# A new order of work in a five-engine kernel: gates, output products, modulation steps and hyena's inverse tiles

## The chip, the cores and the metric

The kernel runs on one core of one Trainium2 chip. The time is the time of one execution on the device, in microseconds (us). A core has five engines that run programs of their own: TensorE (PE, matrix products, with its weight loads shown apart as PEld), VectorE (DVE), ScalarE (ACT), GpSimd (POOL) and SyncE (SP). SP here only issues DMA transfers. TensorE has two clock levels, 1.2 and 2.4 GHz; the granted clock in the profile is 0.50 at the lower and 1.00 at the higher.

## The reference

Two layer blocks are computed in one launch, for 256 tokens of width 1024 and 256 tokens of context. The first block mixes three branches and sends the result through 32 experts; the second has a latent attention and 16 experts, then a hyena mixer and 16 experts. Each is steered by six vectors (shift, scale and gate, twice) that a large product makes out of a condition c, called the modulation. Cut to what the change touches:

```python
def hybrid_layer(x, xc, c, ...):
    sh1, sc1, g1, sh2, sc2, g2 = split(silu(c) @ w_mod + b_mod, 6)      # modulation
    p = (_rms(x) * norm1_w * (1 + sc1) + sh1) @ w_in                     # projections
    yb = latent_attention(q, k, v, kc, vc)                               # 8 heads, softmax
    o, _ = hgrn_bidir(p[OFF_C:OFF_G], pc, lb, ctx_out)                   # gated scan, both ways
    x = x + g1 * (concat([ya, yb, yc]) @ w_out)
    return x + g2 * hier_moe(h2, ...)                                    # 32 experts, 2 for a token

def forget_gate(zf, lb):                                                 # gates of the scan
    log_f = logaddexp(log(lb), log1p(-lb) + log_sigmoid(zf))
    return (1 - lb) * sigmoid(-zf), log_f

def mla_mixer(h, ...):
    lat = h @ w_down
    q = rms(lat[:Q_LORA]) @ w_uq
    kv = rms(lat[Q_LORA:Q_LORA + KV_LORA]) @ w_ukv
    q_nope, k_nope = rms(q_nope), rms(k_nope)                            # then softmax(q k) v
    return o @ w_o

def hyena_mixer(h, ...):
    for o, gate in enumerate((x1, x2)):
        z = gate * irfft(rfft(z) * rfft(filter[o]))                      # products with Fourier tables
    return z @ w_out
```

## The kernel before

Everything is written out by hand in `build`: one function for each engine (`sync_program`, `tensor_program`, `vector_program`, `scalar_program`, `pool_program`). An engine runs its instructions strictly in the order in which its function writes them, so that order, and waits on semaphores by named events (`t.wait_ge(*at("probs", n))`, signalled by `done`), set what runs when. A wait holds up all that stands behind it on the same engine.

The stages, with their place in the span: modulation and projections up to about 142; the first attention, 16 jobs (head, half of the tokens), 142 to 228; the scan (HGRN) to 290; scanned rows and output products `w_out` to 326; routing and expert head to 352; 32 experts to 865; latent attention (MLA) 870 to 1023; 16 experts ("two0") to 1157; hyena 1159 to 1350; 16 experts ("two1") to the end.

**Weights.** SP loads them into a ring of six slots of 2 MB (`SLOTS`, `load`), strictly in order; a load waits until the load six places earlier is `spent` by TensorE. For the latent attention the order is mla_down, uq, ukv, then the twelve loads of a modulation and mla_o.

**Banks.** TensorE's results go to eight banks of 128 x 512 values. `take` hands out banks 0 to 6 in rotation (a bank must be drained by its reader before it is taken again); bank 7 belongs to the modulation and other side work (`hold(7)`).

**Modulation.** `modulation` is a generator in each engine's program, and one `step()` (or `next(behind)`) runs one piece of it at the place where it is written. On TensorE a step is sixteen records of 32 x 512 at L681, with one slot of weights, and four steps make a group. On VectorE each fourth step adds the bias of its group (L1367). GpSimd then stores the sums and only behind that loads the bias of the next group, four DMAs. The latent attention holds the three groups of "mod_two0": a step behind each of mla_down, uq and ukv, and nine in the attention loop (all jobs with n % 4 != 3).

**First attention.** In job n, TensorE turns the probabilities over (L580), runs the values of a head in every second job, a modulation step, and the scores of job n + 2. VectorE finds the maxima, the reciprocal of the sum and scales the probabilities (`over_sum`, L1255). `gate_inputs(n)` puts the gates of the scan among the jobs: at n = 0 the lower bound (a subtraction, L1773, a reciprocal of 128 x 512, L1775, and three small steps), with ScalarE's Exp and the Abs, Exp and Ln of the gates at n = 0 to 2; at n = 3 two `stt` on the logarithms (L1259), at n = 4 and 5 two additions (L1790) and two multiplications (L1794).

**Scanned rows.** For each half of the tokens and each parity of heads, TensorE makes a bank of scanned rows out of narrow products (64 columns); behind the two parities of a half stand `early(0, i)`, the products of `w_out` over six of eight parts; behind all of them the other column half.

**Expert heads.** `stay_busy(n)` runs n products on the unused bank 7 (L746) while VectorE chooses experts.

**Latent attention.** VectorE behind ukv's products: `weighed("qn_c")` (L1255), sums of squares of k (L1262), scaling of k (L2005), `weighed("kn_c")`; TensorE turns over q (`qn_c`) and k (`kn_c`, L580) and then makes the scores.

**Hyena.** For each of two orders, the inverse transform has two halves hv of four tiles each, one bank a tile. For each of four frequency parts f4 VectorE makes a product (L2077 to L2080); TensorE multiplies it with the table `back`. VectorE drains the tiles with the gate (L2086), after all products of both halves.

## Time and profile before

| | us |
|---|---|
| median of three runs | 1487.9 (1485.04 to 1492.44) |
| the profiled run | 1487.25 |
| its span | 1485.4 |
| TensorE busy | 1315.9 (89%) |
| TensorE weight loads | 668.8 (45%) |
| VectorE busy | 560.9 (38%) |
| ScalarE busy | 275.6 (19%) |
| GpSimd busy | 157.6 (11%) |
| mean granted clock | 0.952 |

The span runs from the first to the last instruction of the profiled run. Busy shares are means over stages with different limits. In the timeline a row gives the start, the time, the engine, the line in the code, the operation, what it writes and reads, its shape and the number of records, and in brackets the idle time ahead of it and what ended that. One product of two four-byte operands shows as two records on TensorE.

### The profile page before, as it was taken

What the parts mean: (1) busy time and instruction counts of PE and PEld (TensorE: products, weight loads), DVE (VectorE), ACT (ScalarE), POOL (GpSimd) and SP (SyncE); (2) the same over time, 40 slices, a digit from 0 to 9 for tenths busy, and PEclk for the clock granted to TensorE, in tenths of its full rate; (3) what the DMA queues carried; (4) which work ended last, traced back from release to release, by engine and by line L of the source; (5) the groups of instructions that cost most, each with busy time, mean ns of one, the idle gap of its engine ahead of it and who ended that gap; (6) DMA issues with size and microseconds to landing.
All of it is one profiled execution on the core that took longest, in us unless ns stands there. A gap on an engine that the chain in (4) does not pass through costs nothing.

```text
span 1485.4 us, 15234 instructions
## 1 busy us (share of the span) xinstructions
PE 1315.9 (89%) x6222; PEld 668.8 (45%) x6222; DVE 560.9 (38%) x1251; ACT 275.6 (19%) x581; POOL 157.6 (11%) x193
## 2 busy tenths in 40 slices
PE   4999798899799999898899967799998799889987
PEld 1455235646333334333334333346333687556332
DVE  1364544624333232332332244424223443544223
ACT  2201632103011011001011023323111212203110
POOL 0000100003001101011010123110112000000112
PEclk9999899889899999999999988999999899999999
DMA  9935794728979999999999793995897910584995
GB/s 366 411 150 228 290 385 187 281 116 316 411 328 419 426 426 426 428 417 388 393 422 428 309 361 151 369 406 208 362 426 303 380 42 1 171 370 157 419 428 208
DMA packets 48588, 472.12 MB, mean 318 GB/s; under 512 B 11644, under 2 KB 11919, under 8 KB 21272
## 3 DMA queue, kind: packets, MB, share of 16 engines
q1 hardware_dynamic: 33080, 430.79, 70.6%
q0 software_dynamic: 14224, 36.29, 7.0%
q10 hardware_dynamic: 1200, 3.90, 0.7%
q8 instruction: 54, 0.88, 0.2%
q14 instruction: 30, 0.25, 0.0%
HBM read 466.42 MB, written 29.96 MB: 334 GB/s over the span
## 4 chain that ended last, share of the span: by engine, by line
PE 64%; DMA 18%; DVE 11%; ACT 3%; issue 2%; POOL 1%; SPq 0%; DVEq 0%; POOLq 0%; ACTq 0%
PE bank L575 26%; PE bank L806 17%; DMA weights<-in_up_one 11%; PE bank L842 7%; PE bank L976 5%; PE bank L580 4%; DMA work<-h_two,slot_ids 3%; PE bank L681 3%; DMA weights<-in_mod_one_cols 2%; PE bank L985 2%; PE bank L746 1%; POOL x L2468 1%; ACT work L2113 1%; DVE work L2078 1%; DVE work L1256 1%
## 5 line engine op out<-in xcount | busy, mean ns | idle before, releaser
L806 PE MATMUL bank<-weights,work 128*64 128x512 f32 x1408 | 334.2, 601 | 11.5 <-DMA weights<-in_up_one 11.5
L806 PEld LDWEIGHTS bank<-weights,work 128*64 128x64 f32 x1408 | 110.4, 138 | 213.0 <-issue 194.2
L842 PE MATMUL bank<-weights,work 128*64 128x512 f32 x704 | 162.7, 612 | 12.6 <-ACT work L2215 12.3
L575 PE MATMUL bank<-work 64*128 64x128 f32 (+9 forms) x808 | 113.4, 300 | 7.2 <-DVE work L1865 4.3
L580 PE MATMUL bank<-ident,work 128*128 128x128 f32 x558 | 88.0, 295 | 34.9 <-DVE work L1255 20.1
L580 PEld LDWEIGHTS bank<-ident,work 128*128 128x128 f32 x558 | 65.7, 150 | 81.4 <-DVE work L1255 30.2
L842 PEld LDWEIGHTS bank<-weights,work 128*64 128x64 f32 x704 | 53.9, 141 | 105.8 <-issue 105.8
L1259 DVE SCALAR_TENSOR_TENSOR work<-bank,work,gates_row 128x512 f32<-128x512 f32 x64 | 48.0, 750 | 123.5 <-PE bank L842 123.3
L1574 DVE TENSOR_TENSOR work<-bank,work 128x512 f32<-128x512 f32 x16 | 11.1, 691 | 215.2 <-PE bank L806 215.2
L575 PEld LDWEIGHTS bank<-work 128*64 128x64 f32 (+2 forms) x808 | 67.3, 163 | 54.7 <-issue 31.3
L2204 ACT ACTIVATE work<-bank 128x512 f32<-128x512 f32 (+1 forms) x32 | 15.7, 490 | 396.1 <-PE bank L806 396.1
L575 PE MATMUL bank<-h_cols,weights 128*128 128x256 f32 x384 | 83.1, 379 | 1.4 <-DVE work L2054 1.4
L575 PEld LDWEIGHTS bank<-h_cols,weights 128*128 128x128 f32 x384 | 72.9, 190 | 11.6 <-issue 1.8
L575 PE MATMUL bank<-weights,h_cols 128*128 128x512 f32 (+1 forms) x160 | 73.9, 615 | 2.0 <-DVE spare L1912 1.3
L976 PE MATMUL bank<-weights,h_cols 128*128 128x512 f32 x160 | 71.7, 605 | 0.0
L575 PE MATMUL bank<-weights,work 128*128 128x512 f32 (+1 forms) x152 | 66.4, 592 | 3.7 <-DVE work L1943 3.7
L2113 ACT ACTIVATE work<-bank,affine 128x128 f32<-128x128 f32 (+1 forms) x132 | 50.0, 459 | 98.6 <-PE bank L580 94.8
L681 PE MATMUL bank<-weights,c_rep 128*32 128x512 f32 x448 | 56.9, 628 | 0.0
L575 PE MATMUL bank<-spare,work 128*128 128x256 f32 (+1 forms) x160 | 41.8, 402 | 10.5 <-DVE spare L1413 7.0
L1256 DVE TENSOR_SCALAR work<-bank,affine 128x128 f32<-128x128 f32 (+1 forms) x132 | 45.4, 406 | 11.5 <-PE bank L580 8.3
L575 PEld LDWEIGHTS bank<-weights,h_cols 128*128 128x128 f32 x160 | 31.3, 201 | 36.6 <-issue 35.3
L976 PEld LDWEIGHTS bank<-weights,h_cols 128*128 128x128 f32 x160 | 30.8, 194 | 37.5 <-issue 37.1
(305 smaller groups left out, 1412.1 us busy)
## 6 DMA issues: line engine op xcount, KB each, us to landing
weights<-in_gate_one SPq DMA_DIRECT2D x32, 2048.0 KB, 16.6
weights<-in_up_one SPq DMA_DIRECT2D x32, 2048.0 KB, 18.3
weights<-in_down_one SPq DMA_DIRECT2D x32, 2048.0 KB, 15.0
weights<-in_mod_two_cols SPq DMA_DIRECT2D x24, 2048.0 KB, 12.0
weights<-in_both_two SPq DMA_DIRECT2D x24, 2048.0 KB, 17.5
weights<-in_mod_one_cols SPq DMA_DIRECT2D x12, 2048.0 KB, 18.9
weights<-in_down_two SPq DMA_DIRECT2D x12, 2048.0 KB, 17.9
weights<-in_hy_in_cols SPq DMA_DIRECT2D x6, 2048.0 KB, 21.4
```

What stands on the lines that cost most here:

```text
L575: made = nc.tensor.matmul(out_ap, l, r, start=start and n == 0, stop=stop and n == len(pairs) - 1, skip_group_check=loose)
L580: return nc.tensor.transpose(out_ap, in_ap, ident[0:in_ap.shape[0], 0:in_ap.shape[0]])
L681: made = nc.tensor.matmul(banks[7][32 * j:32 * j + 32, :], rep[:, k0 + k, :], ws[:, k, j * BANK:(j + 1) * BANK], start=k0 + k == 0, stop=k ...
L746: nc.tensor.matmul(banks[7][:, 0:P], ident[:, :], ident[:, :], start=True, stop=True, skip_group_check=True)
L806: made = nc.tensor.matmul(b[halves64[c], 0:width], cols[c][:, k, :], ws[:, k, :], start=k == 0, stop=k == KD - 1, skip_group_check=True)
L842: made = nc.tensor.matmul(b[halves64[c], :], m["act_cols"][j][:, ft, halves64[c]], wd[c][:, ft, hs], start=ft == 0, stop=ft == n_ft - 1, s ...
L976: made = nc.tensor.matmul(b[:, :], h_cols[:, k, i * P:(i + 1) * P], ws[:, k, :], start=k == 0, stop=k == KD - 1)
L985: made = nc.tensor.matmul(b[:, 0:hi - lo], ctx_cols[:, k, i * P:(i + 1) * P], ws[:, k, lo - c0:hi - c0], start=k == 0, stop=k == KD - 1)
L1256: return nc.vector.tensor_scalar(out_ap, p, s1, s2, op0, op1)
L1259: return nc.vector.scalar_tensor_tensor(out=out_ap, in0=p, scalar=s, in1=q, op0=op0, op1=op1)
L2113: made = act(dst[:, k0 + k, :], bv[:, k, :], ACT.Identity, scale=affine[:, n, 1, k0 + k:k0 + k + 1], bias=affine[:, n, 0, k0 + k:k0 + k + 1])
L2204: act(m["gated"][pr % 2], bank_of["gate", layer, pr][:, 0:ff], ACT.Silu).then_inc(*done(A, ("silu", layer, pr)))
```

## The change

Five moves, with the arithmetic unchanged:

- The gates of the scan for n = 0 to 3 leave the first attention and stand among the projections, on VectorE and ScalarE. Those for n = 4 and 5 stay.
- The products of `w_out` are cut in pieces of two to four parts and stand behind each narrow group of scanned rows; one piece, four parts, stands last.
- `stay_busy` runs 14 products instead of 20, and 4 instead of 5, in all three expert heads.
- In the latent attention the twelve steps of the modulation are placed 2 behind mla_down, 1 behind uq, 5 behind ukv and 4 in the loop (n % 3 == 2), on TensorE and VectorE. GpSimd's and SP's programs stay as they are.
- In hyena two inverse tiles share a bank, and VectorE drains them two at a time.

```diff
@@ -746,7 +746,7 @@
                     holder[7] = None
-                stay_busy(20)
+                stay_busy(14)
                 b = take("ranks", layer)
@@ -781,7 +781,7 @@
                                      ).then_inc(*done(T, ("filled", "back", layer, half, i)))
-                stay_busy(5)
+                stay_busy(4)
                 t.wait_ge(*at("hot", layer, 0))
@@ -1088,7 +1088,8 @@
             t.wait_ge(*at("drained", "values", 7))
             t.wait_ge(*at("drained", "ya"))
-            early = lambda c0, i: mixed("w_out", mix_cols, c0, i, 0, 6)
+            pieces = iter([(0, 0, 0, 3), (0, 0, 3, 6), (0, 1, 0, 3), (0, 1, 3, 6),
+                           (BANK, 0, 0, 2), (BANK, 0, 2, 4), (BANK, 0, 4, 6), (BANK, 1, 0, 2), (BANK, 1, 2, 6)])
             for i in range(TT):
@@ -1103,10 +1104,10 @@
                                                   scan_state[d][state_at[d, i][0] % 2][halves64[par], pair, :]) for d in range(2)],
                                         start=False)
-                    made.then_inc(*done(T, ("filled", "scanned", i, par)))
-                early(0, i)
-            for i in range(TT):
-                early(BANK, i)
+                        if pair:
+                            made.then_inc(*done(T, ("filled", "scanned", i, par)))
+                        mixed("w_out", mix_cols, *next(pieces))
+            mixed("w_out", mix_cols, *next(pieces))
             t.wait_ge(*at("o_gated", 1))
@@ -1124,6 +1125,7 @@
                 t.wait_ge(*at("drained", "cols", 2, k0))
             product_rows("mla_down", h_cols, KD, 448, step)
+            step()
             t.wait_ge(*at("lat_scaled"))
@@ -1133,6 +1135,8 @@
             t.wait_ge(*at("drained", "ckv_c", 0))
             product_rows("ukv", ckv_c, 1, 2048, step)
+            for _ in range(4):
+                step()
             t.wait_ge(*at("q_nope", 1))
@@ -1173,7 +1177,7 @@
                 if i == 0 and h:
                     values2(h - 1)
-                if n % 4 != 3:
+                if n % 3 == 2:
                     step()
@@ -1223,12 +1227,15 @@
                                  ).then_inc(*done(T, ("filled", "spectrum", o, hv, f4)))
                 for hv in range(2):
-                    outs = [take("back_time", o, hv, dt) for dt in range(4)]
+                    pairs_ = [take("back_time", o, hv, dt) for dt in (0, 2)]
+                    for dt in (1, 3):
+                        bank_of["back_time", o, hv, dt] = pairs_[dt // 2]
                     for f4 in range(4):
                         t.wait_ge(*at("product", o, hv, f4))
                         for dt in range(4):
-                            made = products(outs[dt][:, 0:TOKENS], [(prod[hv][f4][:, dt * P:(dt + 1) * P], back[:, f4, :])],
-                                            start=f4 == 0, stop=f4 == 3)
+                            made = products(pairs_[dt // 2][:, dt % 2 * TOKENS:(dt % 2 + 1) * TOKENS],
+                                            [(prod[hv][f4][:, dt * P:(dt + 1) * P], back[:, f4, :])],
+                                            start=f4 == 0 and dt % 2 == 0, stop=f4 == 3, loose=True)
                             if f4 == 3:
@@ -1764,13 +1771,14 @@
                 elif c0 == 4 * BANK:
                     with_bias("mod_one", 1)
-
-
-            def gate_inputs(n):
-                if n == 0:
+                    v.wait_ge(*at("log_one"))
+                    for k in range(2):
+                        stt(logs[k], zs[k], 0.0, logs[k], ALU.min, ALU.subtract).then_inc(*done(V, *([("least",)] if k else [])))
+                if c0 == 0:
                     v.wait_ge(*at("bounds"))
-                    v.wait_ge(*at("filled", "ya"))
+                    v.wait_ge(*at("filled", "cols", 0, 6))
                     tt(lb[0], bounds_in, bounds_in, ALU.subtract).then_inc(*done(V, ("bounds_less",)))
+                elif c0 == BANK:
                     v.wait_ge(*at("bounds_exp"))
@@ -1779,11 +1787,10 @@
                     own()
                     ts(lb[1], lb[0], -1.0, 1.0, ALU.mult, ALU.add).then_inc(*done(V, ("bound",)))
-                elif n == 3:
-                    v.wait_ge(*at("log_one"))
-                    for k in range(2):
-                        stt(logs[k], zs[k], 0.0, logs[k], ALU.min, ALU.subtract).then_inc(*done(V, *([("least",)] if k else [])))
-                elif n == 4:
+
+
+            def gate_inputs(n):
+                if n == 4:
                     v.wait_ge(*at("log_bound"))
@@ -1944,6 +1951,7 @@
             copy_out("mla_down", lat, 448)
+            step()
             v.wait_ge(*at("lat_squares"))
@@ -1987,6 +1995,8 @@
                    ).then_inc(*done(V, ("q_nope", i)))
             copy_out("ukv", kv2, 2048)
+            for _ in range(4):
+                step()
@@ -2027,7 +2037,7 @@
                 if i == 0 and h:
                     values2(h - 1)
-                if n % 4 != 3:
+                if n % 3 == 2:
                     step()
@@ -2080,11 +2090,11 @@
                            ).then_inc(*done(V, ("product", o, hv, part)))
                 for hv in range(2):
-                    for dt in range(4):
-                        gate_u = u[:, o * 8 + hv * 4 + dt, :]
-                        v.wait_ge(*at("filled", "back_time", o, hv, dt))
-                        tt(gate_u, bank_of["back_time", o, hv, dt][:, 0:TOKENS], gate_u, ALU.mult
-                           ).then_inc(*done(V, ("drained", "back_time", o, hv, dt)))
+                    for dt in (0, 2):
+                        gate_u = u[:, o * 8 + hv * 4 + dt:o * 8 + hv * 4 + dt + 2, :]
+                        v.wait_ge(*at("filled", "back_time", o, hv, dt + 1))
+                        tt(gate_u, pairs_of(("back_time", o, hv, dt)), gate_u, ALU.mult
+                           ).then_inc(*done(V, ("drained", "back_time", o, hv, dt), ("drained", "back_time", o, hv, dt + 1)))
             residual("hy_out", "mod_two1", "two1")
@@ -2283,29 +2293,33 @@
                     for i in range(TT):
                         root("gelu", i, of=small[:, 20:24])
+                    s.wait_ge(*at("bounds_less"))
+                    act(lb[0], lb[0], ACT.Exp).then_inc(*done(A, ("bounds_exp",)))
                 elif c0 in (2 * BANK, 3 * BANK):
                     root("qk", c0 // BANK - 2, of=small[:, 8:18])
                     root("k_ctx", c0 // BANK - 2, of=small[:, 8:10])
-            copied(("ya",), mix_cols[:, 0:2, :])
-
-
-            def gate_inputs(n):
-                if n == 0:
-                    s.wait_ge(*at("bounds_less"))
-                    act(lb[0], lb[0], ACT.Exp).then_inc(*done(A, ("bounds_exp",)))
+                if c0 == 3 * BANK:
+                    s.wait_ge(*at("drained", "chunk_mix", 1))
+                    s.wait_ge(*at("filled", "cols", CTX_NORM, 6))
+                    for i in range(TT):
+                        s.wait_ge(*at("drained", "proj", c0, i))
+                        s.wait_ge(*at("drained", "ctx_proj", c0, i))
+                    own()
                     for k in range(2):
                         act(logs[k], zs[k], ACT.Abs).then_inc(*done(A))
-                elif n == 1:
                     own()
                     for k in range(2):
                         act(logs[k], logs[k], ACT.Exp, scale=-1.0).then_inc(*done(A))
-                elif n == 2:
                     own()
                     for k in range(2):
                         act(logs[k], logs[k], ACT.Ln, bias=1.0).then_inc(*done(A, *([("log_one",)] if k else [])))
                     s.wait_ge(*at("bound"))
                     act(lb[2], lb[1], ACT.Ln).then_inc(*done(A, ("log_bound",)))
-                elif n == 4:
+            copied(("ya",), mix_cols[:, 0:2, :])
+
+
+            def gate_inputs(n):
+                if n == 4:
                     s.wait_ge(*at("least"))
                     for k in range(2):
                         act(zs[k], zs[k], ACT.Sigmoid, scale=-1.0).then_inc(*done(A, *([("sigmoid",)] if k else [])))
```

On VectorE, in the first attention (rows of before): from the scaling of job 0's probabilities (`work,small 128x512`) to that of job 1's; `h_rows` holds the lower bound.

```order
L1255 TENSOR_SCALAR work<-work,small 128x512
L1773 TENSOR_TENSOR h_rows<-spare 128x512
L1775 RECIPROCAL h_rows<-h_rows 128x512
L1777 TENSOR_TENSOR h_rows<-h_rows 128x512
L1779 TENSOR_TENSOR h_rows<-h_rows 128x512
L1256 TENSOR_SCALAR h_rows<-h_rows 128x512
L1265 TENSOR_REDUCE small<-bank 128x1
L1255 TENSOR_SCALAR small<-small 128x1
L1805 RECIPROCAL small<-small 128x1
L1255 TENSOR_SCALAR work<-work,small 128x512
```

The same engine after the change, from the last projection to job 1's scaling (L1266 is the line that was L1259, L1262 was L1255):

```order
L1755 COPY work<-bank 128x512 x2
L1710 TENSOR_TENSOR spare<-bank,spare 128x512
L1266 SCALAR_TENSOR_TENSOR work<-work 128x1024 x2
L1804 COPY work<-bank 128x512
L1807 COPY work<-bank 128x512 x2
L1272 TENSOR_REDUCE small<-bank 128x1
L1262 TENSOR_SCALAR small<-small 128x1
L1272 TENSOR_REDUCE small<-bank 128x1
L1262 TENSOR_SCALAR small<-small 128x1
L1812 RECIPROCAL small<-small 128x1
L1262 TENSOR_SCALAR work<-work,small 128x512
L1272 TENSOR_REDUCE small<-bank 128x1
```

The five rows on the lower bound are gone between the two scalings, and the two operations on logarithms now stand ahead of the attention's first copies.

On TensorE, in the latent attention, from mla_down's products to the first scores (the difference; L681 is the modulation, L580 the turning over of q and k):

```order
 L575 MATMUL bank<-weights,h_cols 128x448 x16
-L681 MATMUL bank<-weights,c_rep 32x512 x8
+L681 MATMUL bank<-weights,c_rep 32x512 x16
 L580 MATMUL bank<-ident,work 128x128 x8
 L575 MATMUL bank<-weights,work 128x512 x12
 L681 MATMUL bank<-weights,c_rep 32x512 x8
 L575 MATMUL bank<-weights,work 128x512 x8
-L681 MATMUL bank<-weights,c_rep 32x512 x8
+L681 MATMUL bank<-weights,c_rep 32x512 x40
 L580 MATMUL bank<-ident,work 128x128 x40
```

One more step stands behind mla_down and four more ahead of the turning over; these five are gone from the loop behind.

On TensorE, in hyena's second inverse transform, where the first half's last part meets the second half's first (before, with bank numbers; `spare` holds factors of the first half, `filter_out` of the second):

```order
L575 MATMUL bank5<-weights1,spare 128x256
L575 MATMUL bank6<-weights1,spare 128x256
L575 MATMUL bank0<-weights1,spare 128x256
L575 MATMUL bank1<-weights1,spare 128x256
L575 MATMUL bank2<-weights1,filter_out 128x256
L575 MATMUL bank3<-weights1,filter_out 128x256
L575 MATMUL bank4<-weights1,filter_out 128x256
L575 MATMUL bank5<-weights1,filter_out 128x256
```

The same place after the change:

```order
L575 MATMUL bank2<-weights1,spare 128x256 x2
L575 MATMUL bank3<-weights1,spare 128x256 x2
L575 MATMUL bank4<-weights1,filter_out 128x256 x2
L575 MATMUL bank5<-weights1,filter_out 128x256 x2
```

Before, the second half's fourth tile needs bank 5, which holds a tile of the first half; now each half has two banks, and all four are different.

## Rows read from the trace of the kernel before

**Rows 1.** The chain of waits that ended last, share of the span by engine.

```profile
PE 64%; DMA 18%; DVE 11%; ACT 3%; issue 2%; POOL 1%; SPq 0%; DVEq 0%; POOLq 0%; ACTq 0%
```

**Rows 2.** Timeline, TensorE, first attention: start, time, operation, [idle before, what ended it].

```profile
155.82 1.11 PE L580 MATMUL bank<-ident,work 128*128 128x128 f32 x4 [4.98 <-DVE work L1255]
156.87 3.26 PE L681 MATMUL bank<-weights,c_rep 128*32 128x512 f32 x16
...
169.55 0.87 PE L580 MATMUL bank<-ident,work 128*128 128x128 f32 x4 [1.36 <-DVE work L1255]
170.35 3.37 PE L575 MATMUL bank<-work 128*64 128x256 f32 x8
...
185.81 1.94 PE L575 MATMUL bank<-work 128*64 128x256 f32 x8
187.68 1.92 PE L681 MATMUL bank<-weights,c_rep 128*32 128x512 f32 x16
```

**Rows 3.** Timeline, VectorE and ScalarE: end of projections, and job 3 of the attention.

```profile
142.24 0.69 DVE L1797 COPY work<-bank 128x512 f32<-128x512 f32 x1 [3.48 <-PE bank L580]
...
165.75 2.36 DVE L1259 SCALAR_TENSOR_TENSOR work<-work 128x1024 f32<-128x1024 f32 x2 [0.28 <-ACT work L2305]
...
140.93 0.39 ACT L2279 ACTIVATE work<-bank 128x256 f32<-128x256 f32 x1 [9.94 <-PE bank L985]
```

**Rows 4.** Windows: length, busy time (records) by engine, granted clock, DMA share, GB/s.

```profile
290.00:300.00 10.00, 10.00 (x29) 7.18 (x30) 3.05 (x9) 0.20 (x1) 0.00 (x0) 0.52 1.00 395
306.00:314.00 8.00, 8.00 (x16) 4.06 (x16) 2.76 (x8) 0.20 (x1) 0.00 (x0) 0.57 0.00 2
306.00:330.00 24.00, 23.31 (x54) 10.94 (x54) 3.55 (x10) 0.89 (x3) 0.00 (x0) 0.86 0.00 1
```

**Rows 5.** Timeline, TensorE, scanned rows and first output products.

```profile
296.42 6.96 PE L575 MATMUL bank<-weights,h_cols 128*128 128x512 f32 x12
...
307.35 18.62 PE L575 MATMUL bank<-weights,h_cols 128*128 128x512 f32 x36
```

**Rows 6.** Timeline, TensorE and VectorE, head of the 32 experts.

```profile
340.27 6.34 PE L746 MATMUL bank<-ident 128*128 128x128 f32 x40
...
345.28 0.23 DVE L1489 TENSOR_TENSOR work<-small 128x64 f32<-128x64 f32 x1
```

**Rows 7.** Timeline, TensorE, latent attention up to its scores.

```profile
894.74 1.54 PE L580 MATMUL bank<-ident,work 128*128 128x128 f32 x6 [3.63 <-DVE work L1255]
...
922.88 2.55 PE L681 MATMUL bank<-weights,c_rep 128*32 128x512 f32 x16
...
934.42 4.49 PE L580 MATMUL bank<-ident,work 128*128 128x128 f32 x24 [7.09 <-DVE work L2005]
```

**Rows 8.** Timeline, VectorE, latent attention.

```profile
926.49 1.75 DVE L1255 TENSOR_SCALAR work<-bank,spare 128x256 f32<-128x256 f32 x4 [3.88 <-PE bank L580]
...
964.17 0.69 DVE L1367 TENSOR_TENSOR spare<-bank,spare 128x512 f32<-128x512 f32 x1 [4.33 <-DMA spare<-in_ada_b]
```

**Rows 9.** Timeline, GpSimd: store of a group and bias loads, twice.

```profile
947.09 0.60 POOL L166 DMA_DIRECT2D mod_two<-spare  x1 [14.94 <-DVE spare L1367]
953.86 1.97 POOL L166 DMA_DIRECT2D spare<-in_ada_b  x4 [6.17 <-DMA mod_two<-spare]
...
141.01 1.98 POOL L166 DMA_DIRECT2D spare<-in_b_mod  x4 [1.37 <-DMA mod_one<-spare]
```

**Rows 10.** SP's issues from 922 on, KB each, and three loads' median us to landing.

```profile
922.98 0.33 SPq L166 DMA_DIRECT2D weights<-in_mod_two_cols  x1
...
weights<-in_mod_two_cols SPq DMA_DIRECT2D x3, 2048.0 KB, 11.9
```

**Rows 11.** Timeline, TensorE, hyena's inverse transforms.

```profile
1263.91 7.07 PE L575 MATMUL bank<-weights,spare 128*128 128x256 f32 x32
1274.91 7.10 PE L575 MATMUL bank<-weights,filter_out 128*128 128x256 f32 x24 [3.92 <-DVE work L2086]
...
1310.18 6.97 PE L575 MATMUL bank<-weights,filter_out 128*128 128x256 f32 x24 [3.92 <-DVE work L2086]
```

## The prediction

> **What bounds the kernel now.** I read the chain of waits first. TensorE holds 64% of the path, DMA 18%, VectorE 11% [rows 1]. So the path runs through TensorE's order of work, with stretches in which it stands for VectorE or a transfer. Then I read the timeline of TensorE where the change moves something, and for each idle time the engine that ended it. The profiled run took 1487.25 us, 0.65 below the median of the three timed runs (1487.9); its span is 1485.4, so 1.85 us lie around it. My sum is made on the span; the sum itself, being a difference, is then taken from both.
>
> **Gates among projections.** In the first attention VectorE is the engine that TensorE waits for: 4.98 us ahead of job 1's transposes and 1.36 ahead of job 4's, each time for VectorE's scaling of the probabilities (L1255) [rows 2]. Ahead of that scaling stands the work of gate_inputs: in job 0 the reciprocal and four small steps around it, in job 3 two operations on the logarithms. All of it moves into the projections. TensorE also loses its clock behind these holes: sixteen modulation products take 3.26 us in job 1 and 1.92 later, eight products with the values take 3.37 in job 4 and 1.94 later [rows 2]. The sum: 4.98 + 1.36 + (3.26 - 1.92) + (3.37 - 1.94) = 9.1, and the transposes of the two jobs, 1.11 and 0.87 at low clock, give some 0.6 more: **9.7 us**. I bound it by 8 (job 4's hole stays in part, since the reductions and job 5's own additions remain) and 10.5. In the projections TensorE is dense and both other engines stand: ScalarE idles 9.94 us before its copy at 140.93, VectorE 3.48 before its copy at 142.24 [rows 3]. VectorE's two operations on logarithms took 2.36 us together [rows 3] and start at about 138.8, so they end ahead of that copy. ScalarE's block is two each of Abs, Exp and Ln, one small Ln and the table loads between them; I take it to fit into the 9.94. The cost is nothing, with 0 to 1.3 us as its bound, if the block ends late and these copies with it. The reciprocal goes into an earlier hole of VectorE among the projections. The weight stream keeps up: no idle time of TensorE in this loop was ended by a DMA.
>
> **Output products among scanned rows.** The stretch of 36.0 us has two half-clock spells. From 290 to 300 the mean granted clock is 0.52, from 306 to 314 it is 0.57 [rows 4], between the two levels 1.2 and 2.4 GHz. At full clock these would be 10 x 0.48 = 4.8 and 8 x 0.43 = 3.4 us shorter, though TensorE is never idle in them; ahead of each drop ran narrow products (64 columns), and full clock is seen again in the wide ones that begin at 296.42 and 307.35 [rows 5]. With wide products behind each narrow group there is no run of narrow ones left. I take the second spell as gone (3.4) and the first as shorter by the time by which the wide products come earlier, 5.5 us less some 2 us of narrow work between them, at half pay: 1.8. Together **5.2 us**, bounds 2.5 (the first spell stays and a short second one too) and 7. VectorE's chain behind the last scanned half stays hidden under the six wide products left behind it, which take over 5 us.
>
> **Fewer idle products.** In the first expert head the twenty products of stay_busy take 6.34 us [rows 6], so six fewer are 1.9; but the ranks wait for VectorE's last choice, ready at 345.51 [rows 6], where the idle products end at 346.5. Gain 0.8, with 0.2 for the short fill behind: **1.0 us**. The later two heads end their fill just when the choice is ready; I take 0 there, and up to 0.8 each as a bound.
>
> **Two inverse tiles a bank.** In each of hyena's two inverse transforms TensorE stands 3.92 us for VectorE's drain (L2086) [rows 11]: the second half needs banks that only come free when VectorE has made all eight products. Behind the hole the clock falls: 24 matmul records in 7.10 us where 32 took 7.07 before it [rows 11]. With two banks a half, the second half starts at once; its four factors are ready 2.1 us apart and its end follows VectorE's last by one group of products. Per transform 3.92 + (7.10 - 7.07 x 24/32 = 1.8) less 0.4 for waiting on the last factor = 5.35; two make **10.7 us**, bounds 9.5 and 11.
>
> **Modulation in the latent attention.** Here the change adds a wait. Eight steps, not three, stand ahead of the attention loop. The one behind mla_down is free: TensorE idles 3.63 us there [rows 7], and the fill may keep the clock up, worth -1 (0 to -1.8). The four behind ukv are not, for two reasons.
> First, weights. SP issues in order, and the load of step 6 waits for ukv's slot: it goes out at 922.98, when ukv's last products are done, and the next two right behind; their median time to landing is 11.9 us [rows 10]. So step 7 has its weights at about 935.2, and at 4.9 us for 2 MB in a full stream (some 426 GB/s) step 6 at 930.3 and step 8 at 940.1; TensorE, in order, comes to qn_c's transposes at about 942 instead of 925.4.
> Second, the bias. VectorE's eighth step adds the bias of group 1, and this is loaded by GpSimd only after group 0 is stored. Before, this store went out at 947.09, the bias DMAs at 953.86, and VectorE got on at 964.17 after standing 4.33 [rows 8, 9]: 6.8 + 10.3 us. GpSimd is free for the store at 947.09 - 14.94 = 932.15 [rows 9]; group 0 is added at about 926. So the bias lands at 932.15 + 17.1 = 949.2. Behind that step VectorE has the scaling of qn_c (926.49 before [rows 8]), the sums of squares, k's scaling and kn_c; TensorE waits for them already now, 7.09 us [rows 7]. All move from 926.5 to 949.9: **+23 us**. What the loop gives back: five of nine steps leave it, 5 x 1.92 [rows 2] = 9.6, and 4.33 of VectorE's standing goes, which is partly the same time; some jobs then wait for the softmax instead: **-9**. Net 23 - 9 - 1 = **+13**, bounds +7 and +16.
> The Trainium skill (DMA: Bandwidth & Descriptors, section "Anatomy of one DMA — SWDGE (gpsimd) path") gives such a DMA about 2.0 us plus its bytes at 436 GB/s, so the store and the bias would take some 4 us (an estimate from that page), and the part would come to +7. This trace agrees with it where the queues are nearly empty (the first rival's row) and not in the weight stream.
>
> **Sum:** -9.7 - 5.2 - 1.0 - 10.7 + 13 = -13.6. The 1485.4 becomes 1471.8, the run 1473.7, and beside the median about **1474 us**. The gains ahead of the 32 experts (15.9) pass through the weight stream, since its slots wait for TensorE: the DMA share is 0.00 from 306 to 330 [rows 4].
>
> **Rivals.**
> 1. The bias comes quickly. With queues nearly empty GpSimd waited 1.37 us for the store [rows 9], not 6.17. With a bias as quick it is there before 940, and the weights of step 8 (940.1) decide: VectorE goes on at 943.6, +17 - 10 = +7, and the time is 1468. Against it: the weight stream that made 6.8 + 10.3 runs just there.
> 2. The moved steps are hidden altogether: weights and bias come in time, the stretch gains 10. 1487.9 - 26.6 - 10 = 1451. Against it: the load at 922.98.
> 3. The other side: the experts' weight stream ends when it ends. DMA has 18% of the path [rows 1], and if the stream, not TensorE, sets the end of the 32 experts, the 15.9 is swallowed; then +13 - 10.7 = +2.3, 1490. It decides once more than 13.6 of the 15.9 is lost. Against it: the stream's restart depends on TensorE's releases [rows 4].
> 4. Fewer idle products let the clock fall in the expert heads. The first head's 6.34 us for 40 records [rows 6] are partly at half clock; if each of the three heads runs as many products again slowly, at some 2.7 us each (an estimate from that row, 6.34 less 3.6), that is 8 us, 1482. Against it: only six products are taken away, and VectorE's choice is what the head waits for.
>
> **How the numbers follow.** The forecast has a chance of 0.70, its own range 1467 to 1481 from the bounds (the gate part 1.7, scanned rows 2.7, hyena 1.2, attention 6, not all on one side). Rival 1 gets 0.10, rival 2 0.05, rival 3 0.08, rival 4 0.07. The range of 8 in 10 takes in rivals 1 and 4 and leaves out 2 and 3: 1463 to 1484. A measurement of this kernel tells about 0.5% (7.4 us) from no change, so faster is below 1480.5: nearly all of the forecast and rivals 1 and 2, 0.80; within it rivals 3 and 4 and the upper end, 0.17; slower 0.03.
>
> **What would show it.** Gates: no idle time ended by VectorE ahead of jobs 1 and 4, the loop shorter by nearly 10. Scanned rows: one spell of half clock, not two. Hyena: no wait on L2086 between the halves. Latent attention: VectorE standing for the bias (a DMA from in_ada_b) right ahead of qn_c, TensorE idle for weights in modulation's line L681 and for kn_c, near 20 us more ahead of the first scores, and a loop shorter by 9. The prediction is wrong if that wait isn't there, if the 32 experts end no earlier than before, or if the granted clock in the heads drops.

## The result, and the profile after the change

The changed kernel took 1481.4 us in the median of 20 runs, the kernel before 1489.5 in as many beside it: a ratio of 0.9949, with an interval of 0.9930 to 0.9968. That is 7.6 us less (4.8 to 10.4). The forecast was 13.6 us less. The direction was right; the size was little more than half of what was forecast.

The profiled run of after took 1489.8 us, 8 us more than the median of its kernel; the one of before lay 2 us under its own. The two spans can therefore not be subtracted, and the comparison goes stage by stage. The profiled run of e6 was the slowest of its ten, over 1.5% above the fastest, with 10 us lost in the scan, so only its two attentions are read. One correction to the description ahead of the prediction: the modulation in the latent attention is that of "mod_two1", the one in the first attention and the scan "mod_two0"; nothing else in it changes.

The page of after, with its span, busy times and the chain's shares [rows 1]:

```profile
span 1487.9 us, 15144 instructions
PE 1310.2 (88%) x6180; PEld 669.3 (45%) x6180; DVE 560.9 (38%) x1243; ACT 278.3 (19%) x583; POOL 157.5 (11%) x193
PE 65%; DMA 18%; DVE 10%; ACT 2%; POOL 2%; issue 2%; SPq 0%; DVEq 0%; POOLq 0%; ACTq 0%
```

The shares are as before. The stages are not. The table gives the time between the starts of the same rows in the two timelines of TensorE.

| stage | before | after | difference | forecast |
|---|---|---|---|---|
| first attention, job 0 to job 15 | 75.65 | 74.78 | -0.9 | -9.7 |
| scan and scanned rows, job 15 to the end of the early output products | 102.87 | 98.90 | -4.0 | -5.2 |
| first expert head, fill to ranks | 6.18 | 5.28 | -0.9 | -0.8 |
| latent attention, first turning over to the end of its output products | 143.15 | 161.91 | +18.8 | +13 |
| second head, fill to ranks | 4.65 | 5.88 | +1.2 | 0 |
| hyena, first inverse product to the last output product's transposes | 68.53 | 58.59 | -9.9 | -10.7 |

Three stages came out near the forecast: scanned rows, first head and hyena. The first two of them owe this to luck, as the experiments show below. Three did not: the first attention, the latent attention and, by 1.2 us, the second head.

**First attention.** TensorE's timeline of after, answering [rows 2]:

```profile
151.78 0.65 PE L580 MATMUL bank<-ident,work 128*128 128x128 f32 x4
152.37 1.92 PE L681 MATMUL bank<-weights,c_rep 128*32 128x512 f32 x16
...
200.22 1.12 PE L580 MATMUL bank<-ident,work 128*128 128x128 f32 x4 [8.09 <-DVE work L1262]
201.26 3.67 PE L575 MATMUL bank<-work 128*64 128x256 f32 x8
```

The hole ahead of job 1 is gone, and its modulation step takes 1.92 us, not 3.26. But ahead of job 9 stands a new hole of 8.09 us, with half clock behind it. It names VectorE, so VectorE's row comes next:

```profile
198.09 0.69 DVE L1374 TENSOR_TENSOR spare<-bank,spare 128x512 f32<-128x512 f32 x1 [10.39 <-DMA spare<-in_ada_b]
```

VectorE adds the bias of a group and stood 10.39 us for its transfer. In the kernel before, the same sum stood 3.45 us, for TensorE's step:

```profile
200.17 0.69 DVE L1367 TENSOR_TENSOR spare<-bank,spare 128x512 f32<-128x512 f32 x1 [3.45 <-PE bank L681]
```

GpSimd's timeline of after shows when the bias was issued:

```profile
167.71 0.58 POOL L166 DMA_DIRECT2D mod_one<-spare  x1 [23.69 <-DVE spare L1374]
173.89 0.76 POOL L166 DMA_DIRECT2D affine<-mod_one  x1 [5.60 <-DMA mod_one<-spare]
174.65 1.09 POOL L166 DMA_DIRECT2D gates_row<-mod_one  x2
175.72 2.01 POOL L166 DMA_DIRECT2D spare<-in_ada_b  x4
```

The bias (`in_ada_b`) goes out behind a store and three other loads, and 22.4 us after its issue VectorE had it. In the kernel before, the same loads were issued at 184.38, and VectorE had them 15.8 us later at the latest. The transfers by themselves, from issue to landing (KB each, median us), before and after:

```profile
spare<-in_ada_b POOLq DMA_DIRECT2D x4, 64.0 KB, 9.4
```

```profile
spare<-in_ada_b POOLq DMA_DIRECT2D x4, 64.0 KB, 15.5
```

The Trainium skill (DMA: Bandwidth & Descriptors, section "Anatomy of one DMA — SWDGE (gpsimd) path") puts such a transfer at some 2 us plus its bytes, 2.2 us for 64 KB (an estimate from that page). The trace does not agree here: beside the weight stream, with three loads ahead, the median took seven times that.

**Scanned rows.** Windows of after, answering [rows 4] (bounds, length, busy times by engine with records, granted clock, DMA share, GB/s):

```profile
288.00:300.00 12.00, 11.09 (x30) 6.38 (x30) 2.40 (x5) 0.00 (x0) 0.00 (x0) 0.62 0.79 304
306.00:314.00 8.00, 8.00 (x31) 4.62 (x29) 2.38 (x8) 0.21 (x1) 0.00 (x0) 1.00 0.02 8
```

The second spell of half clock is gone, as foretold: 1.00 where 0.57 stood. The first is still there (0.62 over its 12 us).

**Latent attention.** TensorE's timeline, answering [rows 7], and behind it the loop's first jobs:

```profile
889.56 0.88 PE L580 MATMUL bank<-ident,work 128*128 128x128 f32 x6 [1.92 <-DVE work L1262]
...
925.02 3.45 PE L681 MATMUL bank<-weights,c_rep 128*32 128x512 f32 x16 [2.37 <-DMA weights<-in_mod_two_cols]
929.92 1.92 PE L681 MATMUL bank<-weights,c_rep 128*32 128x512 f32 x16 [1.44 <-DMA weights<-in_mod_two_cols]
934.82 3.02 PE L681 MATMUL bank<-weights,c_rep 128*32 128x512 f32 x16 [2.98 <-DMA weights<-in_mod_two_cols]
...
951.08 5.21 PE L580 MATMUL bank<-ident,work 128*128 128x128 f32 x24 [10.80 <-DVE work L2015]
...
970.14 3.35 PE L681 MATMUL bank<-weights,c_rep 128*32 128x512 f32 x16
```

Three waits for weights, one for VectorE, and a loop that begins at half clock (3.35 us for a step that takes 1.92 at full clock). VectorE's row, answering [rows 8], and GpSimd's, answering [rows 9]:

```profile
943.38 0.69 DVE L1374 TENSOR_TENSOR spare<-bank,spare 128x512 f32<-128x512 f32 x1 [22.79 <-DMA spare<-in_ada_b]
```

```profile
926.66 0.60 POOL L166 DMA_DIRECT2D mod_two<-spare  x1
932.26 1.98 POOL L166 DMA_DIRECT2D spare<-in_ada_b  x4 [5.00 <-DMA mod_two<-spare]
```

The bias chain is the foretold one: GpSimd free of q, 5.6 us for the store, 11.1 for the bias (6.8 and 10.3 were taken).

**Hyena**, answering [rows 11]: no wait of 3.92 us is left, and the second transform waits 0.46 for a product.

```profile
1283.02 5.34 PE L575 MATMUL bank<-weights,filter_out 128*128 128x256 f32 x24
...
1313.07 6.01 PE L575 MATMUL bank<-weights,filter_out 128*128 128x256 f32 x24 [0.46 <-DVE filter_out L2090]
```

### The profile page after: what moved, and what is told of

It reads as the page before. It is cut to its first block, busy times and chain, and to the rows that moved or that the text cites. A ratio compares the mean times of both kernels' runs of the same rounds, so it can differ in the third digit from the quotient of the medians.

```text
span 1487.9 us, 15144 instructions
## 1 busy us (share of the span) xinstructions
PE 1310.2 (88%) x6180; PEld 669.3 (45%) x6180; DVE 560.9 (38%) x1243; ACT 278.3 (19%) x583; POOL 157.5 (11%) x193
## 4 chain that ended last, share of the span: by engine, by line
PE 65%; DMA 18%; DVE 10%; ACT 2%; POOL 2%; issue 2%; SPq 0%; DVEq 0%; POOLq 0%; ACTq 0%
PE bank L575 26%; PE bank L806 18%; DMA weights<-in_up_one 8%; PE bank L842 8%; PE bank L976 5%; PE bank L580 4%; DMA work<-h_two,slot_ids 3%; PE bank L681 2%; DMA spare<-in_ada_b 2%; DMA weights<-in_mod_one_cols 2%; PE bank L985 2%; DMA work<-filter_nyquist 1%; POOL x L2482 1%; ACT work L2123 1%; DVE work L1263 1%
## 5 line engine op out<-in xcount | busy, mean ns | idle before, releaser
L806 PEld LDWEIGHTS bank<-weights,work 128*64 128x64 f32 x1408 | 114.4, 139 | 210.0 <-issue 189.7
L575 PE MATMUL bank<-work 64*128 64x128 f32 (+9 forms) x808 | 118.1, 314 | 7.0 <-DVE work L1872 3.8
L580 PE MATMUL bank<-ident,work 128*128 128x128 f32 x558 | 88.7, 297 | 39.0 <-DVE work L1262 19.1
L580 PEld LDWEIGHTS bank<-ident,work 128*128 128x128 f32 x558 | 66.0, 151 | 86.8 <-issue 29.8
L842 PEld LDWEIGHTS bank<-weights,work 128*64 128x64 f32 x704 | 53.5, 140 | 104.8 <-issue 104.8
L575 PEld LDWEIGHTS bank<-work 128*64 128x64 f32 (+2 forms) x808 | 72.1, 174 | 50.8 <-issue 27.5
L1266 DVE SCALAR_TENSOR_TENSOR work<-bank,work,gates_row 128x512 f32<-128x512 f32 x64 | 48.0, 751 | 118.4 <-PE bank L842 118.2
L1581 DVE TENSOR_TENSOR work<-bank,work 128x512 f32<-128x512 f32 x16 | 11.1, 692 | 216.2 <-PE bank L806 216.2
L2214 ACT ACTIVATE work<-bank 128x512 f32<-128x512 f32 (+1 forms) x32 | 15.7, 491 | 393.9 <-PE bank L806 393.9
L575 PE MATMUL bank<-h_cols,weights 128*128 128x256 f32 x384 | 83.1, 379 | 1.3 <-DVE h_cols L1263 1.3
L575 PEld LDWEIGHTS bank<-h_cols,weights 128*128 128x128 f32 x384 | 72.9, 190 | 11.3 <-ACT h_cols L2123 1.5
L575 PE MATMUL bank<-weights,h_cols 128*128 128x512 f32 (+1 forms) x160 | 73.6, 606 | 2.0 <-DVE spare L1919 1.3
L575 PE MATMUL bank<-weights,work 128*128 128x512 f32 (+1 forms) x152 | 66.2, 590 | 3.8 <-DVE work L1950 3.7
L681 PE MATMUL bank<-weights,c_rep 128*32 128x512 f32 x448 | 59.2, 652 | 7.7 <-DMA weights<-in_mod_two_cols 6.8
L575 PE MATMUL bank<-spare,work 128*128 128x256 f32 (+1 forms) x160 | 42.5, 407 | 10.5 <-DVE spare L1420 7.0
L1263 DVE TENSOR_SCALAR work<-bank,affine 128x128 f32<-128x128 f32 (+1 forms) x132 | 45.4, 406 | 11.5 <-PE bank L580 8.4
L976 PEld LDWEIGHTS bank<-weights,h_cols 128*128 128x128 f32 x160 | 31.0, 195 | 37.7 <-issue 37.6
L575 PEld LDWEIGHTS bank<-weights,work 128*128 128x128 f32 x152 | 29.1, 196 | 36.0 <-issue 28.7
## 6 DMA issues: line engine op xcount, KB each, us to landing
weights<-in_gate_one SPq DMA_DIRECT2D x32, 2048.0 KB, 15.5
weights<-in_down_one SPq DMA_DIRECT2D x32, 2048.0 KB, 14.8
```

The lines of the kernel that those rows point to most:

```text
L575: made = nc.tensor.matmul(out_ap, l, r, start=start and n == 0, stop=stop and n == len(pairs) - 1, skip_group_check=loose)
L580: return nc.tensor.transpose(out_ap, in_ap, ident[0:in_ap.shape[0], 0:in_ap.shape[0]])
L681: made = nc.tensor.matmul(banks[7][32 * j:32 * j + 32, :], rep[:, k0 + k, :], ws[:, k, j * BANK:(j + 1) * BANK], start=k0 + k == 0, stop=k ...
L806: made = nc.tensor.matmul(b[halves64[c], 0:width], cols[c][:, k, :], ws[:, k, :], start=k == 0, stop=k == KD - 1, skip_group_check=True)
L842: made = nc.tensor.matmul(b[halves64[c], :], m["act_cols"][j][:, ft, halves64[c]], wd[c][:, ft, hs], start=ft == 0, stop=ft == n_ft - 1, s ...
L976: made = nc.tensor.matmul(b[:, :], h_cols[:, k, i * P:(i + 1) * P], ws[:, k, :], start=k == 0, stop=k == KD - 1)
```

## The experiments

Ratios are to the kernel before, run on the same chip beside each. One part of the change alone means the lines of the diff ahead that belong to it, in the kernel before. "The loop" is the time from job 0 to job 15 of the first attention (75.65 us before) or, in the latent attention, from the first scores to the end of its output products (75.4 before); "the stretch" of the latent attention is that of the table (143.15 before).

### The parts by themselves (e1, e3, e4, e9)

> The kernel before with one part of the change: the gates of n = 0 to 3 among the projections. Theory 1 (a bias takes the gain): VectorE frees job 1 and job 4 as foretold, but in job 8 it stands some 10 us for the bias of the next group (a DMA from in_ada_b), which GpSimd loads only behind a store and three other loads; TensorE then idles some 8 us ahead of job 9, and from job 0 to job 15 the loop takes 74 to 76 us, as before (75.7). Time within 0.3% of before. Theory 2 (the prediction's own account, with the gain lost later or in the spread of runs): no such wait, loop 66 us, 9 to 10 us less, 0.6 to 0.7% faster.

Measured: 0.9950 (0.9923 to 0.9977), 7.4 us less. Neither theory as written. The loop took 70.1 us. VectorE's sum stood hardly longer than before (3.45 us):

```profile
192.83 0.69 DVE L1367 TENSOR_TENSOR spare<-bank,spare 128x512 f32<-128x512 f32 x1 [4.47 <-PE bank L575]
```

The row names the scores (L575), for which this sum does not wait; the step that it needs had ended at 191.7, so the last 1.1 us were probably the bias, 16.7 us after its issue, but the trace does not name it. TensorE's hole ahead of job 9 is 2.17 us, against 1.14 before and 8.09 in after. So the gain of the gates is real, 7.4 (3.4 to 11.5) of 9.7, and what the bias takes from it differs from run to run. The gain does not all lie where it was foretold: in this run's trace the loop is 5.6 us shorter than before, and the stretch from job 15 to the end of the early output products 4.5 us (98.4 against 102.9).

> The kernel before with one part of the change: the modulation's steps moved in the latent attention. Theory 1 (bias behind the store, priced from the profile of after: first scores 23 us later, loop shorter by some 5 to 9, head at part clock): 14 to 19 us slower than before, 0.9 to 1.3%. The prediction's own price was 13 us. A rival (weights alone, the bias quick): 7 us. Theory of no cost: 10 us faster.

Measured: 1.0066 (1.0043 to 1.0090), 9.8 us more (6.4 to 13.4); the medians differ by 11.6. The profiled run, again above its median, has the stretch of the latent attention at 159.1 us against 143.2: the first scores came 26.1 us later than before, and the loop, here at full clock from its first job, took 65.2 us against 75.4.

> The kernel before with one part of the change: two inverse tiles a bank. Theory: both waits of 3.92 us on VectorE's drain gone, the stretch from the first inverse transform to the last output product 10 to 10.7 us shorter, 0.65 to 0.7% faster. Rival: the experts behind it take the gain back (their weights set the end), under 0.3%.

Measured: 0.9905 (0.9871 to 0.9938), 14 us less (9 to 19); 10.6 by the medians. The stretch took 59.5 us against 68.5 to 69.8 in the kernels without this part. Nothing behind it is seen to take it back. The run also had the bias's wait in the first attention, with the gates where they were before (19.3 us from issue to VectorE's sum, and a loop of 84.0 us), so this wait does not need the move of the gates:

```profile
206.01 0.69 DVE L1370 TENSOR_TENSOR spare<-bank,spare 128x512 f32<-128x512 f32 x1 [7.24 <-DMA spare<-in_ada_b]
```

> The kernel before with one part of the change: output products among the scanned rows. The prediction's term: 5.2 us (0.35%), second half-clock spell gone. Theory 3 (the half-clock spells around the scan move from run to run, so that one profile oversizes the term): from job 15 to the end of the stretch 98.4 us against 98.4 to 102.9 in the kernels without this part; gain 0 to 4.5, mean some 2 to 3 us, ratio 0.997 to 1.000.

Measured: 0.9974 (0.9950 to 0.9998), 3.9 us less (0.3 to 7.4). From job 15 to the end of the early output products the run took 98.2 us.

### The bias ahead of the store (e2, e6, e7), and the move undone (e5)

In GpSimd's program (cut), `bias_in` being the four bias loads:

```diff
                     yield
                     g.wait_ge(*at("drained", name, n))
+                    if n != groups[-1]:
+                        bias_in(*m, n + 1)
+                    elif ahead:
+                        bias_in(*ahead, ahead[4][0])
                     g.dma_start(stored[name][cols]...
                     g.wait_ge(*at("stored", name, n))
```

> The gates among projections, and in GpSimd's program the bias of the next group is loaded as soon as VectorE has added the last one, ahead of the store and of the loads of scales and gates; VectorE waits for the store of the last group before it writes the sums again. Theory 1: no wait for a bias in the first attention, loop 66 to 67 us, 9 us or more less than the kernel before (0.6%), and some 4 us more in the latent attention, where VectorE stood 4.33 us for a bias. Theory 2: no difference to the gates alone.

Measured: 0.9952 (0.9922 to 0.9982). The loop took 66.9 us, as theory 1 had it, and no wait for a bias is left. In all nine kernels that load the bias first it took 65.6 to 67.4 us, in the four with moved gates and the old order 68.5 to 74.8. But the time is that of the gates alone: a gain of some 3 us cannot be told here. The 4 us in the latent attention did not come: its loop took 75.0 us against 75.4, since VectorE, without the wait for the bias, stands 3.96 us for TensorE's step at the same place.

> The changed kernel with the modulation's steps of the latent attention put back where they stood before (1, 1, 1 and nine in the loop). Theory 1 (the move costs what the bias makes it cost, 13 to 19 us): first scores 23 us earlier behind ukv, 13 to 19 us faster than the changed kernel, ratio to before 0.982 to 0.986. Theory of the prediction's total with a cheap move (7 us): ratio 0.990. If the experts in front swallow the gains, no better than 0.993.

Measured: 0.9866 (0.9826 to 0.9906). Against the changed kernel, 0.9949 / 0.9866: the move costs 0.84%, 12 us (some 6 to 19 by the two intervals).

> The changed kernel, all its parts, and the bias of the next group loaded ahead of the store instead of behind it. Theory 1: no wait for a bias in the first attention; in the latent attention the bias is there some 5.5 us earlier, then the weights of the eighth step decide (TensorE through it at about 20 us behind ukv's products, as in after), so first scores 5 to 6 us earlier than in after, and some 4 to 8 us less in all where a run had a hole in the first attention: ratio to before 0.988 to 0.992. If weights alone decide: no difference in the latent attention.

Measured: 0.9913 (0.9881 to 0.9946), 3 us under the changed kernel by the medians and 5 by the ratios, within the intervals. In the latent attention theory 1 failed: the first scores stand 90.4 us behind its start, as in after (90.3; before 67.8). TensorE and VectorE of this run:

```profile
938.67 3.64 PE L681 MATMUL bank<-weights,c_rep 128*32 128x512 f32 x16 [6.39 <-DMA weights<-in_mod_two_cols]
...
951.42 5.28 PE L580 MATMUL bank<-ident,work 128*128 128x128 f32 x24 [6.96 <-DVE work L2017]
```

```profile
942.38 0.69 DVE L1376 TENSOR_TENSOR spare<-bank,spare 128x512 f32<-128x512 f32 x1 [21.35 <-PE bank L681]
```

VectorE stands nearly as long, but for TensorE's eighth step, which waits for its weights; that step ended 75.1 us behind the start, 71.0 in after. Why the weights came later here the runs do not show.

> The changed kernel without the move in the latent attention and with the bias ahead of the store. Theory 1: the first attention 66 to 67 us in every run, so 0 to 8 us less than without that (mean some 3), ratio 0.980 to 0.985. If the bias rarely decides once the move is undone: same as that kernel within 0.2%.

Measured: 0.9867 (0.9816 to 0.9917), no different from e5. Without the move the bias does not decide a time that can be told.

### Weights early, and both early (e13, e14)

In SP's program (cut), `behind` being the twelve loads of the modulation:

```diff
-            load(("uq", 0), a["uq_cols"][0])
-            load(("ukv", 0), a["mla_w_ukv_2"][0])
-            for _ in modulation_loads(*MODULATIONS[2]):
+            next(behind)
+            next(behind)
+            load(("uq", 0), a["uq_cols"][0])
+            next(behind)
+            load(("ukv", 0), a["mla_w_ukv_2"][0])
+            for _ in behind:
                 pass
```

> The changed kernel, and SP loads the first three pieces of the modulation ahead of the weights of uq and ukv, so that the pieces of steps 4 to 8 wait for slots that come free earlier. Theory 4 (two limits nearly level: the bias and the weights of the eighth step; either alone makes the move dear): no wait for weights behind ukv, TensorE at the turning over of q some 9 us earlier, but VectorE still stands for the bias as in after, first scores as in after within 2 us, time as after (ratio 0.993 to 0.997). Theory 5 (late weights alone): first scores 10 us earlier, ratio 0.988.

Measured: 0.9937 (0.9906 to 0.9968): as after. Theory 4. (This file's lines stand four lower: L685 is the modulation, L584 the turning over; VectorE's sum is at L1378.)

```profile
913.91 7.07 PE L685 MATMUL bank<-weights,c_rep 128*32 128x512 f32 x64 [0.92 <-DVE spare L1378]
920.91 1.97 PE L584 MATMUL bank<-ident,work 128*128 128x128 f32 x16
943.97 5.38 PE L584 MATMUL bank<-ident,work 128*128 128x128 f32 x24 [21.09 <-DVE work L2019]
```

```profile
936.26 0.69 DVE L1378 TENSOR_TENSOR spare<-bank,spare 128x512 f32<-128x512 f32 x1 [22.50 <-DMA spare<-in_ada_b]
```

All four steps run in a row, and the 10 us that TensorE wins by it (61.1 us from the start of the stretch to the turning over of q, 70.9 in after) it gives back waiting for VectorE, which waits for the bias. First scores: 90.4 us, a third time.

> As the last, and the bias of the next group is loaded ahead of the store and between the two halves of GpSimd's work on q, so some 14 us earlier than in after. Theory 4: only now VectorE goes on some 10 us earlier, the stretch from the start of the latent attention to the end of its loop takes 143 to 150 us against 162 in after and 143 in before, ratio to before 0.983 to 0.989. If the move costs something else (steps on TensorE's path ahead of the loop): 155 us or more.

Measured: 0.9879 (0.9830 to 0.9927). First scores at 80.2 us, the stretch 145.3 us against 162.

```profile
911.18 7.07 PE L685 MATMUL bank<-weights,c_rep 128*32 128x512 f32 x64 [0.92 <-DVE spare L1380]
...
931.50 5.12 PE L584 MATMUL bank<-ident,work 128*128 128x128 f32 x24 [11.35 <-DVE work L2021]
```

```profile
923.80 0.69 DVE L1380 TENSOR_TENSOR spare<-bank,spare 128x512 f32<-128x512 f32 x1 [12.76 <-DMA mod_two<-spare]
```

What VectorE waits for now is the store of group 0, issued behind the four bias loads: a third limit, some 10 us earlier than the other two. Of the 16.6 us that the stretch lost against after, 10.1 are the earlier first scores; the other 6.5 are the loop (65.1 us against 71.6), whose first jobs ran at full clock, as they did in e3 with both limits in place. By its time the move now costs nothing that can be told (0.9866 in e5 without it), and brings nothing.

### Steps where TensorE waits anyway (e8, e10, e15)

The move in another form: one step more behind mla_down (e8), and two (e10) or three (e15, with e13's order of loads) between the turning over of q and of k. All with the bias first and the other parts of the change. TensorE's lines of e10 (cut); the steps on VectorE move likewise:

```diff
             rows_to_cols("qn_c", ...)
+            for _ in range(2):
+                step()
             t.wait_ge(*at("k_nope", 1))
             rows_to_cols("kn_c", ...)
```

> As the last, and one step more of the modulation behind mla_down, where TensorE waits for VectorE, with eight steps in the loop instead of nine. Expected: the step is hidden behind the wait of 3.6 us, uq's first products at full clock, loop 1.9 us shorter: 2 to 3 us less than the last, ratio 0.979 to 0.983.

Measured: 0.9807 (0.9767 to 0.9846); the loop took 73.0 us against 75.0 in e7, first scores no later (71.0 and 70.9). By the ratios it is 9 us under e7, within the intervals; the trace accounts for 2.

> All parts but the move in the latent attention; the bias ahead of the store; one modulation step more behind mla_down, and two steps between the turning over of q and of k, where TensorE waits 7.1 us for VectorE; six steps stay in the loop. Theory (steps are free where TensorE waits and their weights have landed, dear where one of their weights or the bias is late): no later first scores, loop 3.8 us shorter than with one step moved, ratio 0.976 to 0.980. Rival (the second of the two waits for weights past the turning over of k): first scores 1 to 4 us later, same time as with one step.

Measured: 0.9801 (0.9767 to 0.9835). In the trace as expected: first scores at 66.9 us, loop 69.3, the stretch 136.2 against 143.9 in e8. By the times the two cannot be told apart.

> As the run with two steps ahead of the turning over of k, with three steps there, five in the loop, and the loads in the earlier order. Expected: all three hidden in the 7 us for which TensorE waits there, stretch from the start of the latent attention to the end of its loop 134 to 135 us against 136, time 1 to 2 us less, ratio 0.975 to 0.980. If three are one too many: first scores 1 to 2 us later and no gain.

Measured: 0.9770 (0.9727 to 0.9813), median 1455.3 us; stretch 133.8 us. Three steps fit and 1.87 us of the wait are left:

```profile
910.29 5.36 PE L685 MATMUL bank<-weights,c_rep 128*32 128x512 f32 x48
917.52 2.84 PE L584 MATMUL bank<-ident,work 128*128 128x128 f32 x24 [1.87 <-DVE work L2019]
```

This is the fastest by its ratio, some 1.8% under the changed kernel; e12 below is level with it.

### Scanned rows and idle products, taken out again (e11, e12)

> As the last, without the output products among the scanned rows. The prediction's term: 5.2 us slower than the last. Theory 3: 0 to 4 us slower, mean some 2.

Measured: 0.9795 (0.9763 to 0.9826), against 0.9801 with them: nothing. The stretch took 98.4 us without and 98.2 with. In the windows that hold the second spell, e11 first, then e10:

```profile
294.00:302.00 8.00, 8.00 (x21) 3.81 (x21) 2.76 (x8) 0.20 (x1) 0.00 (x0) 0.79 0.09 39
```

```profile
294.00:302.00 8.00, 8.00 (x31) 4.73 (x30) 3.05 (x9) 0.20 (x1) 0.00 (x0) 1.00 0.24 104
```

The part does take the spell away, but with the gates moved it cost only half as much: 0.79, not the 0.57 of [rows 4]. The stretch without this part took 101.9 to 102.9 us where the gates stood in the attention (before, e3, e4) and 98.4 to 98.5 where they had been moved (e1, e2, e11).

> As the run before the last, with 20 and 5 idle products in the expert heads as before the change. The prediction's term: 1.0 us slower, all in the first head (6.2 us from its first idle product to the ranks against 5.3), nothing in the later two. Rival (fewer idle products let the clock fall): the same or faster, with full clock in the ranks and gathers of the heads.

Measured: 0.9778 (0.9738 to 0.9819), median 1454.7: not slower. The head took 5.3 us with the full fill too. In e1, e2, e4 and e9, which also have the full fill, it took 5.3 to 5.4. Whether the fill costs anything depends on the clock in that run: forty records in e1's third head and in e12's,

```profile
1342.67 6.34 PE L746 MATMUL bank<-ident 128*128 128x128 f32 x40
```

```profile
1319.60 4.71 PE L746 MATMUL bank<-ident 128*128 128x128 f32 x40
```

and only the first outlasts VectorE's choice.

## Why the prediction was wrong in size

**Gates.** The holes ahead of jobs 1 and 4 closed, by the foretold amounts. The step that failed is its last one, "The weight stream keeps up: no idle time of TensorE in this loop was ended by a DMA": true of the kernel before, and the wrong question, since it put the bias at nothing. VectorE stands between: it waits for the bias, and TensorE for VectorE. This is the kind of chain that the prediction priced for the latent attention, in a second place. The room for the bias did not shrink: its issue and the step whose sum it joins both came 9 us earlier, 15.7 us apart before (184.38 to 200.1) and 15.4 in after (175.72 to 191.1). The transfer grew, from a median of 9.4 us to 15.5. In the 4 us ahead of its issue the DMA engines were half idle before, and busy in after (windows, before first; the last three figures are the granted clock, the DMA share and GB/s):

```profile
180.40:184.40 4.00, 4.00 (x21) 1.30 (x21) 3.28 (x6) 3.04 (x5) 1.86 (x4) 0.61 0.50 201
```

```profile
171.70:175.70 4.00, 4.00 (x22) 1.15 (x20) 3.10 (x6) 3.25 (x5) 1.81 (x3) 0.67 0.99 422
```

So it was in the other kernels: with the gates in place and such a gap (e3, e9) the median was 9.5 and 9.2 us, with the gates moved and no gap (e1, e5, e13) 11.9 to 12.3. A likely reading is that a TensorE that loses no time there leaves the weight stream no gap, and the bias then shares the engines with it. It is not shown: e4 had the gap (a share of 0.37) and took 14.8. The term was -9.7; the loop shows -0.9 in the profiled run of after, and -8.2 to -10.1 in the nine kernels that load the bias first; by the times the part brings -7.4 (3.4 to 11.5).

**Scanned rows.** The mechanism was right: no run with this part shows the second spell. The step that failed is the sum: 5.2 us came from one profile of a clock that falls and rises at other moments in other runs, and was added to the gates' gain. Alone the part brings 3.9 us (0.3 to 7.4), on top of the gates nothing that can be told (e10, e11). The two parts take the same microseconds off this stretch: the gates alone bring it to 98.4 us, this part alone to 98.2, both to 98.2. That the table's -4.0 is near the forecast of -5.2 is luck. Why the spells cost less once the gates have moved, the runs do not show.

**Idle products.** 0.9 us in the first head where the clock is low, nothing where it is not (e12). The 1.0 was a price for one level of the clock, and the -0.9 in the table shows that level and not the fill: with the old fill this head took 5.3 to 5.4 us in five of the seven kernels that have it.

**Hyena.** Right: 10.7 foretold, 9.9 in the trace, 14 (9 to 19) by the ratio of e4 and 10.6 by its medians.

**Latent attention.** Right in its mechanism and, by the times, in its size: the move costs 12 us (e5) or 10 (e3), against 13. Both reasons, the weights and the bias, were in the trace as written, and the first scores came 22.6 us later in after (22 foretold, 23 less 1) and 26.1 in e3. The term that was off in the profiled run of after is what the loop gives back: 3.8 us, not 9. There TensorE, after 10.8 us of standing, ran its first jobs at half clock (3.35 us for the step at 970.14, 1.92 later); where these ran at full clock the loop gave back 10.2 (e3) and 10.3 (e14). The first rival, in which a quick bias makes it 7, found no support: e6 had the bias earlier and its first scores no earlier, because the weights came as late; e13 had the weights early and won nothing, because of the bias. Only with both (e14) did the first scores come 10 us earlier.

With these sizes the sum is -7.4 for the gates, 0 for the scanned rows and the fill, -10.6 to -14 for hyena and +10 to +12 for the move: -6 to -11, where 7.6 (4.8 to 10.4) were measured. Each of these sizes is uncertain by 3 to 7 us, so the sum agrees and proves no single one. The swallowing of gains by the experts (third rival) did not happen: the 32 experts took 519.3 us before and 518.8 after. The fourth rival, a clock that falls for want of idle products, is not borne out: the granted clock did drop in the second head of after, worth 1.2 us, but over the three heads of all profiles the fill ran below full clock in 8 of 21 heads with the old fill and in 10 of 30 with the new one.

## What to carry to other kernels

When work moves on an in-order engine, list every wait of the engines on which the path depends, with the room that it has, and not only the waits that cost something now: here a transfer with 15 us of room and no cost became the next hole as soon as it took longer. A moved step is free only where the engine stands anyway and its inputs have landed; of two inputs that are level, taking one delay away shows nothing, and both must go before the gain is seen. A gain that comes from clock spells in one profile is worth a range that begins at zero, and such a gain is not added to that of a neighbouring stretch before it is known that both do not remove the same time.

## What the runs showed of the hardware

Two things were not expected. Four bias loads of 64 KB, issued beside the weight stream of the first attention, were there for VectorE's sum within 15.9 us in the kernel before, e3 and e9 and only after 17.4 to 22.4 us in e4, e5, e13 and after; after and e13, which run the same program up to there, differ by 4 us. And TensorE's half-clock spells lie at other places from run to run. e7 and e8 run the same program up to the latent attention; the same six records, the first output products among the scanned rows, e7 first:

```profile
280.42 2.84 PE L575 MATMUL bank<-weights,h_cols 128*128 128x512 f32 x6
```

```profile
282.01 5.14 PE L575 MATMUL bank<-weights,h_cols 128*128 128x512 f32 x6
```

The granted clock was 1.00 from 280 to 283 in e7 and 0.57 from 282 to 287.5 in e8. Of the changed kernel's twenty runs, which spread over 23 us, the five above 1489 us had a mean granted clock of 0.944 to 0.949, the four below 1478 us one of 0.954 to 0.962. That is a correlation; what moves the spells was not tried.
